# The next step's first half projection is issued ahead of the current step's outputs

## The diff under test

In the first three steps of each head, half 0 of the next step is issued right behind half 9 and ahead of the outputs. A step other than a head's first then begins with its first scores. The first step of a head keeps its half 0 where it was. No instruction is added or left out.

```diff
         def step(h, g, last):
             n, b = NG * h + g, g % 2
-            project_half(h, g, 0)
+            if g == 0:
+                project_half(h, g, 0)
             for d in range(2):
                 wait_count(pe, loaded[d][b], (2 * h + g // 2 + 1) * LOADS * DMA)
...
             project_half(h, g, 9)
+            if g < NG - 1:
+                project_half(h, g + 1, 0)
             if not (last and g == NG - 1):
                 outputs(pe, h, g)
```

## The computation

```python
def chunk_scan(q, k, v, log_f, s0):          # per head, chunks of the sequence
    def step(state, inp):
        qc, kc, vc, gc = inp
        bcum = jnp.cumsum(gc, axis=2)
        o_inter = jnp.einsum("bhtd,bhde->bhte", qc * jnp.exp(bcum), state)
...
        scores = jnp.einsum("bhtd,bhsd,bhtsd->bhts", qc, kc, decay)
        o_intra = jnp.einsum("bhts,bhse->bhte", scores, vc)
        b_end = bcum[:, :, -1:, :]
        state = state * jnp.exp(b_end)[:, :, 0, :, None] + jnp.einsum(
            "bhsd,bhse->bhde", kc * jnp.exp(b_end - bcum), vc)
        return state, o_inter + o_intra

def mix_stream(h, w_in, lb_f, lb_b, s0_f, s0_b, hn_w, w_four, b_four, w_out):
    p = h @ w_in
    i_in, z_f, z_b, q_in, gate_a, u_f, gate_f = split_proj(p)
    v = to_heads(i_in).astype(F32)
    q = jax.nn.silu(to_heads(q_in).astype(F32))
    k_f, g_f = forget_gate(to_heads(z_f), lb_f)
    k_b, g_b = forget_gate(to_heads(z_b), lb_b)
    o_f, s_f = chunk_scan(q, k_f, v, g_f, s0_f)
    flip = lambda t: jnp.flip(t, axis=1)
    o_b, s_b = chunk_scan(flip(q), flip(k_b), flip(v), flip(g_b), s0_b)
```

## The kernel as it stood

| | before |
|---|---|
| median of three runs | 2139.47 us (2137.39 to 2141.04) |
| the profiled execution's own time | 2142.53 us |
| its span | 2140.7 us |
| PE busy | 2073.6 us (97%) |
| DVE busy | 1529.3 us (71%) |
| ACT busy | 537.8 us (25%) |
| mean granted TensorE clock | 0.991 |

### Profiler output for the unedited kernel

The page is one execution under the profiler, slowest core; times in us unless marked ns, Lnnn a source line. Parts: engine busy times, 40 slices in busy tenths (PEclk is TensorE's granted clock), DMA queues, the critical chain, the costliest instruction groups (busy, mean ns, idle before and its releaser), DMA issues.

```text
span 2140.7 us, 51176 instructions
## 1 busy us (share of the span) xinstructions
PE 2073.6 (97%) x21168; PEld 1772.9 (83%) x21168; DVE 1529.3 (71%) x3271; ACT 537.8 (25%) x964; POOL 74.6 (3%) x109
## 2 busy tenths in 40 slices
PE   5899999999999999999999999999998999999997
PEld 2799998898888888888888888888887887888886
DVE  4865854144878878788878788799998885554554
ACT  3721134211122212222122222122224343221221
POOL 0001101000000000000000000000000010000000
PEclk9899999999999999999999999999999999999999
DMA  9534555322424333333334243334335476445351
GB/s 378 189 123 146 170 170 150 112 82 92 137 85 141 106 107 115 108 124 109 116 97 135 90 129 115 100 120 125 113 95 199 187 272 224 139 143 177 128 191 51
DMA packets 226862, 299.08 MB, mean 140 GB/s; under 512 B 14995, under 2 KB 155951, under 8 KB 223308
## 3 DMA queue, kind: packets, MB, share of 16 engines
q1 hardware_dynamic: 142332, 178.38, 25.8%
q10 hardware_dynamic: 73952, 81.18, 11.3%
q0 software_dynamic: 10352, 36.25, 5.3%
HBM read 198.16 MB, written 97.59 MB: 138 GB/s over the span
## 4 chain that ended last, share of the span: by engine, by line
PE 88%; DVE 7%; DMA 2%; ACT 1%; issue 1%; SPq 1%; ACTq 0%; DVEq 0%
PE all_bank L61 19%; PE all_bank L63 19%; PE all_bank L62 19%; PE all_bank L1487 5%; PE all_bank L1493 5%; PE all_bank L1490 5%; PE all_bank L1565 3%; PE all_bank L1341 2%; PE all_bank L1521 2%; PE all_bank L1508 2%; PE all_bank L1558 1%; PE all_bank L71 1%; PE all_bank L1547 1%; PE all_bank L1340 1%; DVE hidden_h_lo L478 1%
## 5 line engine op out<-in xcount | busy, mean ns | idle before, releaser
L61 PE MATMUL all_bank<-hidden_h_hi,head_hi 128*128 128x512 f32 x718 | 288.5, 402 | 0.0
L63 PE MATMUL all_bank<-hidden_h_hi,head_lo 128*128 128x512 f32 x718 | 280.4, 391 | 0.0
L62 PE MATMUL all_bank<-hidden_h_lo,head_hi 128*128 128x512 f32 x718 | 279.7, 390 | 0.0
L1603 ACT ACTIVATE head_projected<-all_bank 128x512 f32<-128x512 f32 x148 | 88.6, 598 | 729.5 <-PE all_bank L63 461.7
L1487 PE MATMUL all_bank<-hidden_h_hi,head_hi 128*128 128x512 f32 x466 | 192.1, 412 | 0.7 <-DVE head_lo L1645 0.2
L1701 DVE RECIPROCAL head_inverse<-head_gate 128x448 f32<-128x448 f32 x64 | 185.0, 2923 | 0.0
L1493 PE MATMUL all_bank<-hidden_h_hi,head_lo 128*128 128x512 f32 x466 | 182.1, 391 | 0.0
L1490 PE MATMUL all_bank<-hidden_h_lo,head_hi 128*128 128x512 f32 x466 | 182.1, 391 | 0.0
L63 PEld LDWEIGHTS all_bank<-hidden_h_hi,head_lo 128*128 128x128 f32 x718 | 134.8, 188 | 29.0
L61 PEld LDWEIGHTS all_bank<-hidden_h_hi,head_hi 128*128 128x128 f32 x718 | 134.9, 188 | 27.6
L62 PEld LDWEIGHTS all_bank<-hidden_h_lo,head_hi 128*128 128x128 f32 x718 | 135.1, 188 | 25.5
(11 more groups left out here) (315 smaller groups left out, 4777.6 us busy)
## 6 DMA issues: line engine op xcount, KB each, us to landing
head_raw<-in_w_in POOLq DMA_DIRECT2D x37, 512.0 KB, 4.9
head_value<-value_rows SPq DMA_DIRECT2D x64, 256.0 KB, 4.6
head_query<-piece_query SPq DMA_DIRECT2D x64, 256.0 KB, 5.6
head_out<-head_o ACTq DMA_DIRECT2D x64, 256.0 KB, 2.6
tail_o<-head_out SPq DMA_DIRECT2D x32, 512.0 KB, 5.9
front_raw<-in_w_in SPq DMA_DIRECT2D x19, 512.0 KB, 4.4
front_stage<-in_x SPq DMA_DIRECT2D x16, 512.0 KB, 6.5
front_w_mod<-in_w_ada SPq DMA_DIRECT2D x8, 1024.0 KB, 13.7
```

The source lines that it names most:

```text
L61: nc.tensor.matmul(out, st_hi, mv_hi, start=start, stop=False)
L62: nc.tensor.matmul(out, st_hi, mv_lo, start=False, stop=False)
L63: return nc.tensor.matmul(out, st_lo, mv_hi, start=False, stop=stop)
L1603: nc.scalar.activation(projected[unit % 2][:], ps_proj[unit % 2][:], PIECES[name][1], scale=PIECES[name][2]).then_inc(proj_copied, 1)
```

## Timing with the edit

Run time stayed within half a per cent, up by 0.21%.

| | before | after |
|---|---|---|
| median | 2140.26 us (8 runs, 2137.39 to 2144.38) | 2145.49 us (8 runs, 2143.57 to 2149.72) |
| ratio, 95% interval | | 1.0021 (1.0013 to 1.003) |
| the profiled execution's own time | 2142.53 us | 2146.09 us |
| its span | 2140.7 us | 2144.3 us |

The kernel became slower by 0.21%, which is 4.5 us of 2140 (2.8 to 6.4 us by the interval; the two medians differ by 5.2 us). L1341, L1340, L1487 and L1508 keep theirs.

A forecast was written before the change was run, and what follows sets the result against it. PE was taken as the bound, hardly ever stopping. Up to 0.4 us lost at 16 of 24 meetings, about 6 us, third meetings about 0, taken as 5.5 us in all, gave 2145 us, range 2139.5 to 2150.

The forecast's parts named there:

- The main cause: At 16 of the 24 meetings, outputs end 2.7 us later, DVE writes far operands behind them, PE waits: about 6 us.
- No gain to be had: Between half 9 and L1508: no wait to fill, outputs idle 0.0; the order itself gives some hundredths of a microsecond.
- The size at a short meeting: DVE begins near 832.45, not 831.11; second operands ready near 835.1 to 835.2, wanted near 834.8; PE loses about 0.4 us.
- The third meeting: Outputs twice as long, DVE works on each direction behind PE's next, L1508 is just met: about 0.
- The last two heads: DVE may already be late there: loss smaller or, if its delay reaches the later levels, larger.
- The way to the other side: One change fewer before score matmuls gives 0.1 to 0.2 us at 24 meetings, about 2136 us; over 0.2% faster: chance 0.06.

## Looking back

### Why the prediction was right

A meeting is here the place where one step of a head ends and the next begins. It is short behind a head's first and second step, whose outputs are half as long (16 short meetings), and long at the third. Its length is read from the start of the first state product to the start of the second projection matmul behind the second set of score matmuls.

- **The main cause.** The kernel became slower by 4.5 us (2.8 to 6.4) because the moved half delays the outputs, VectorE may write the next far operands only behind the outputs that read the old ones, and TensorE then waits for the second direction's far keys in the middle of its second set of score matmuls, 16 times, for 0.34 us each: 5.4 us in the trace. This was the forecast, and it is shown: with the moved half left in place and only the far keys computed ahead of that wait, the kernel took 2139.9 us against 2141.72 us of the kernel before run beside it (ratio 0.9991, 0.9982 to 1.0). The same edit without the moved half gave 1.0001 (0.9992 to 1.0009), so it brings nothing of its own.
- **No gain to be had.** The forecast said that no wait stood where the half was put: the outputs had an idle time of 0.0 before, and they have 0.0 after; at all 16 short meetings they begin 0.23 us behind the last projection matmul, which is the pace of those matmuls themselves. That step held. The idle time that stood ahead of the score matmuls, 3.9 us, is all in the last step of the last head, which has no half projections.
- **The size at a short meeting.** The forecast put the outputs 2.7 us later; they begin 7.23 us behind the first state product instead of 4.52 us, 2.71 us later. It had DVE begin 1.34 us later; it is 1.26 us. It had PE lose about 0.4 us; PE lost 0.34 us. The 0.4 was the upper end of its own sum, in which the second direction's operands are ready near 835.1 to 835.2 and wanted near 834.8: 0.3 to 0.4 us. VectorE (DVE) then began 0.08 us earlier than forecast, and PE started 0.05 us behind DVE's end, which the forecast had left out.
- **The third meeting.** Forecast about 0, because the longer outputs let DVE do one direction while PE makes the other's; measured 13.18 us for 13.21 us. With the half moved at that meeting alone the ratio was 0.9996 (0.9987 to 1.0005), and no wait appeared.
- **The last two heads.** The forecast left open that DVE might already be late there, and took some off the sum for it (5.5 of about 6 us). DVE was not late with the far operands: the four short meetings there lost 0.30 to 0.35 us like the others. Nor did the delay grow at a later level: PE's waits there (L1547 before, L1548 after, six waits, all in these heads) took 3.1 us before and 3.0 us after. So the part taken off was not borne out, and the sum came out because a meeting had been sized a little too high: two small errors that cancel.
- **How near the number came.** 2145 us against 2145.49 us is partly luck. The forecast started from a median of 2139.47 us, and eight runs of the same kernel gave 2140.26 us; the loss itself is known only to lie between 2.8 and 6.4 us by the runs, and is 5.2 us by the lengths of the meetings.
- **The way to the other side.** A gain of 0.1 to 0.2 us at each meeting from fewer changes between kinds of matmul did not come: where the waits are gone, with the far keys first, a short meeting takes 11.40 us against 11.44 us, 0.04 us. With the half put between the two directions' outputs, which has one change of kind more than the kernel before, a short meeting took 11.44 us and the ratio was 1.0003 (0.9994 to 1.0011).

How the waiting time is read matters here. The profile's idle time ahead of these score matmuls got a new part of only 3.7 us in 16 waits, 0.23 us each, while the distance from start to start rose by 0.34 us each. The idle time counts from the recorded end of the matmul before. At one short meeting the first direction's half began at 836.73 and had its recorded end at 837.18; without a wait the second half begins 0.30 us behind the first (the mean before), so near 837.03. It began at 837.41: 0.38 us late, of which the gap shows 0.24 us. Less the 0.04 us that the new order saves, that is the 0.34 us. The Trainium skill says in "Perfetto Trace Analysis", section "Tensor Engine Instruction (MATMUL, LD_WEIGHTS)", that TensorE's profiled end is an estimate and not an observation. No run here shows how that end is made. What the trace shows is that the records overlap: one of these matmuls has a duration of 0.18 us, yet unhindered 64 of them start and end within 0.73 us, so a next one starts long before the recorded end of the one ahead, and a short wait need not leave a gap.

### What to carry to other kernels

Work moved ahead of a reader also moves the time at which the tile it reads may be written again. Before such a move, look for who writes that tile next and by how much that writer is early: here its result was ready 0.98 us early at a short meeting, the move made the reader 2.7 us later, and 1.3 us of that reached the writer, which is 0.3 us more than it had to spare. Where the slack is short, write ahead of the wait whatever the late reader does not read, or put the moved work between the reader's parts, so that the writer does one part while the other is read; both took the loss back here. And a busy share of 97% says nothing about a place. A group's idle time of 0.0 there, together with a start at the pace of the matmuls ahead of it, says that there is no wait to fill.

### What the runs showed of the hardware that was not expected

A change between the wide projection matmuls and the outputs' matmuls costs next to nothing here: the order with one change fewer was worth 0.04 us at a short meeting and 0.01 to 0.03 us at a third one, against 0.1 to 0.2 us thought possible. VectorE also starts soon behind TensorE: both with the change and with the far keys computed ahead of the wait, the far queries start 0.04 us behind the recorded end of the first direction's last output, at all 16 short meetings. The other way, with the change, the second half of the score matmuls starts 0.05 to 0.06 us behind the recorded end of VectorE's far keys at those meetings.
